# Another order of an attention step's work in the queues, and mixing products grouped by their rows

## The diff under test

It has two parts. In the list `ROUND`, the pieces are put into another order. On TensorE `tt` comes ahead of `score` part 3, and `score` part 0 of the step three ahead comes behind `val` part 2. On VectorE the order of the attention pieces themselves stays as it was, but the gaps fall elsewhere among them: `loc` part 0 is queued right behind the scan and ahead of the last gap (one round earlier in the list, for the same step), `loc` parts 1 and 2 stand ahead of the first gap, `loc` part 3 ahead of the second, and `e` part 1 ahead of the third. ScalarE's order is unchanged. In `mixd`, the four products of 128 rows are issued first and the four of 32 rows behind them; only the first product of the bank carries the start flag and only the last the stop flag.

```diff
-ROUND = [("sig", 2, 0), ("val", -1, 3), ("loc", 1, 0), ("xc", 0, 0), ("xt", 0, 0), ("gap", 0, 0), ("loc", 1, 1),
-         ("loc", 1, 2), ("score", 2, 1), ("score", 2, 2), ("gap", 0, 1), ("loc", 1, 3), ("val", 0, 0), ("e", 0, 0),
-         ("loc", 1, 4), ("sig", 2, 1), ("sig", 2, 2), ("gap", 0, 2), ("score", 2, 3), ("tt", 1, 0), ("sig", 2, 3),
-         ("e", 0, 1), ("val", 0, 1), ("score", 3, 0), ("e", 0, 2), ("e", 0, 3), ("scan", 1, 0), ("val", 0, 2),
-         ("gap", 0, 3)]
+ROUND = [("sig", 2, 0), ("val", -1, 3), ("xc", 0, 0), ("loc", 1, 1), ("xt", 0, 0), ("loc", 1, 2), ("gap", 0, 0),
+         ("score", 2, 1), ("loc", 1, 3), ("score", 2, 2), ("gap", 0, 1), ("e", 0, 0), ("loc", 1, 4), ("val", 0, 0),
+         ("sig", 2, 1), ("sig", 2, 2), ("e", 0, 1), ("gap", 0, 2), ("tt", 1, 0), ("sig", 2, 3), ("e", 0, 2),
+         ("score", 2, 3), ("val", 0, 1), ("e", 0, 3), ("scan", 1, 0), ("val", 0, 2), ("score", 3, 0),
+         ("loc", 2, 0), ("gap", 0, 3)]
...
                     lo, hi = 32 * (m % 8 // 2), 32 * (m % 8 // 2) + 32
-                    for gi in range(4):
-                        ch = slice(gi * 128, (gi + 1) * 128)
-                        e0.matmul(bank[:, ch], lhsT=uT[m % 2][:, ch], rhs=MM[:, ch], start=True, stop=False)
+                    chs = [slice(gi * 128, (gi + 1) * 128) for gi in range(4)]
+                    for gi, ch in enumerate(chs):
+                        e0.matmul(bank[:, ch], lhsT=uT[m % 2][:, ch], rhs=MM[:, ch], start=(gi == 0), stop=False)
+                    for gi, ch in enumerate(chs):
                         inst = e0.matmul(bank[:, ch], lhsT=uH[1 - m // 8][lo:hi, ch], rhs=MH[lo:hi, m % 2, ch],
-                                         start=False, stop=True)
+                                         start=False, stop=(gi == 3))
                     inst.then_inc(s_bg, 1)
```

## What the kernel has to compute

```python
hn = rms_norm(h, g_mix_pre)
proj = hn @ w_in                        # (2, 8192, 1024) @ (1024, 2048)
u, q, k, v = split(proj)                # 512 each; 8 heads of 64
y_pool = pool_mixer(u)                  # trailing means over 2, 4, 8, 16 tokens minus the token, then a 128x128 map
# stick-breaking attention, strictly causal
z = q @ k.T * 64**-0.5
a = sigmoid(z) * exp(sum of log_sigmoid(-z) over the keys between s and t)
o = a @ v
y_sb = rms_norm(o) * g_sb
h = h + rms_norm(concat([y_pool, y_sb]) @ w_out)
h = h + rms_norm(sqrelu(rms_norm(h) @ w_up) @ w_down)
h = h + sigmoid(h @ w_gate) * rms_norm(p @ w_ple)
```

## The kernel as it stood

| | |
|---|---|
| median of 3 runs | 1700.97 us (1700.90 to 1701.19) |
| span of the profiled execution, slowest core | 1696.9 us (the cores: 1691.0 to 1696.9) |
| busy over the span | TensorE 1538.1 us, VectorE 1174.5, ScalarE 1028.7, GpSimd 339.5 |
| 100 to 200 us, busy | TensorE 91.8 us, VectorE 76.4, ScalarE 70.5 |
| 500 to 600 us, busy | TensorE 88.1 us, VectorE 94.8, ScalarE 85.6; granted TensorE clock 0.92 |
| 900 to 1000 us, busy | TensorE 93.4 us, VectorE 81.3, ScalarE 79.1; granted TensorE clock 0.90 |
| 1200 to 1690 us, busy | TensorE 486.2 us, VectorE 209.0, ScalarE 161.2 |

### One profiled run, no edit

One profiled execution on the slowest core, in us unless ns is written; L12 is line 12 of the kernel. 1 busy time (PEld: TensorE's weight loads), 2 busy tenths in 40 slices (PEclk: granted clock), 3 DMA queues, 4 the chain that ended last, 5 costly groups with the idle time before them and its releaser, 6 DMA issues.

```text
span 1696.9 us, 40814 instructions; the slowest of 8 cores (1691.0 to 1696.9 us)
## 1 busy us (share of the span) xinstructions
PE 1538.1 (91%) x14472; PEld 850.5 (50%) x14472; DVE 1174.5 (69%) x1946; ACT 1028.7 (61%) x1457; POOL 339.5 (20%) x521
## 2 busy tenths in 40 slices
PE   4998999998898898978879999699999999999997
PEld 2544444443444443434434434466666666666664
DVE  3357788989999999999998877634444444444344
ACT  4567778878888887878787877423333333333332
POOL 2112221322333313323332111201010011101010
PEclk9999999999999899999979988699999999999999
DMA  8973333253242324232255344272222222222221
GB/s 229 213 168 80 79 72 86 79 95 86 60 72 65 77 47 85 47 59 34 35 119 124 80 136 133 97 198 83 71 71 85 71 90 95 83 71 80 76 77 51
DMA packets 94789, 155.20 MB, mean 91 GB/s; under 512 B 22528, under 2 KB 65152, under 8 KB 92544
## 3 DMA queue, kind: packets, MB, share of 16 engines
q1 hardware_dynamic: 72768, 109.71, 20.3%
q0 software_dynamic: 21824, 42.87, 16.0%
HBM read 182.80 MB, written 29.39 MB: 125 GB/s over the span
## 4 chain that ended last, share of the span: by engine, by line
PE 72%; DVE 8%; issue 8%; ACT 8%; DMA 2%; POOL 1%; SPq 1%; DVEq 0%; ACTq 0%; POOLq 0%
PE BG L1324 14%; PE Z L1338 13%; PE PX L1297 7%; PE Z L1223 7%; PE BG L1087 5%; PE BG L1074 5%; ACT FT L1547 4%; PE PX L1364 3%; PE PX L1041 3%; DVE MS L1754 2%; PE BG L1149 2%; PE PX L1256 2%; PE PX L1262 2%; PE Z L1216 2%; PE BG L1101 1%
## 5 line engine op out<-in xcount | busy, mean ns | idle before, releaser
L1547 ACT ACTIVATE FT<-Z 128x1024 f16<-128x1024 f32 x576 | 570.8, 1030 | 137.1 <-PE PX L1297 83.6
L1297 PE MATMUL PX<-FT,BIG 128*64 128x256 f16 x2304 | 246.6, 300 | 16.7 <-DVE FT L1769 5.7
L1324 PEld LDWEIGHTS BG<-MS,BIG 128*128 128x128 bf16 x4096 | 241.0, 98 | 27.6 <-issue 1.4
L1324 PE MATMUL BG<-MS,BIG 128*128 128x128 bf16 x4096 | 251.8, 220 | 1.1 <-DVE MS L1706 1.1
L1613 ACT ACTIVATE MS<-BG 128x512 f32<-128x512 f32 x128 | 76.5, 598 | 287.4 <-PE BG L1324 286.8
L1223 PE MATMUL Z<-MS,BIG 64*128 64x256 bf16 x2304 | 218.5, 284 | 27.1 <-ACT FT L1547 26.5
L956 POOL COPY MS<-MS 128x4 f16<-128x4 f16 x112 | 116.6, 1041 | 568.0 <-DVE MS L1754 567.8
L1754 DVE TENSOR_TENSOR_SCAN MS<-PX,MS 128x520 f16<-128x520 f16 x144 | 178.0, 1236 | 51.3 <-PE PX L1256 49.2
L1297 PEld LDWEIGHTS PX<-FT,BIG 128*64 128x64 f16 x2304 | 113.2, 114 | 146.4 <-issue 128.9
L1840 DVE TENSOR_TENSOR FT<-MS 128x512 bf16<-128x512 f32 x64 | 44.3, 693 | 187.7 <-ACT MS L1613 187.7
L1223 PEld LDWEIGHTS Z<-MS,BIG 64*128 64x128 bf16 x2304 | 87.9, 96 | 148.2 <-issue 126.0
(11 more groups left out here) (181 smaller groups left out, 2310.9 us busy)
## 6 DMA issues: line engine op xcount, KB each, us to landing
BIG<-xkp SPq DMA_DIRECT2D x64, 512.0 KB, 4.7
FT<-g_post SPq DMA_DIRECT2D x47, 512.0 KB, 4.1
wuscr<-w_up POOLq DMA_DIRECT2D x32, 256.0 KB, 4.9
wdscr<-w_down POOLq DMA_DIRECT2D x32, 256.0 KB, 4.4
BIG<-wuscr SPq DMA_DIRECT2D x2, 4096.0 KB, 18.4
BIG<-wdscr SPq DMA_DIRECT2D x2, 4096.0 KB, 20.3
BIG<-xtp POOLq DMA_DIRECT2D x14, 512.0 KB, 9.4
XT<-xtp POOLq DMA_DIRECT2D x14, 512.0 KB, 8.9
```

Source lines behind the costliest of these rows:

```text
L1297: inst = e0.matmul(OB[lo:hi, :], lhsT=FVP[pr][:, at + lo:at + hi], rhs=F[k % 3][:, slot, hh * 256:(hh + 1) * 256], start=(t == 0 and part ...
L1324: inst = e0.matmul(BG[r % 2][:, i * 128:(i + 1) * 128], lhsT=WUP[:, kc, (4 * q + i) * 128:(4 * q + i + 1) * 128], rhs=hnT[b % 2][:, kc, :] ...
L1547: e0.activation(out=F[k % 3][:, 1 + 2 * a:3 + 2 * a, :].rearrange("p j (h t) -> p j h t", h=2), in_=Z[n % 2][:, :].rearrange("p (h j t) -> ...
```

## Measured

Change in run time: -1.5%.

The changed kernel took 1675.31 us (median of 4 runs, 1672.64 to 1677.45) against 1700.93 us for the kernel before beside it: ratio 0.985, 95% interval 0.9833 to 0.9867. That is 25.6 us faster, more than twice the 11 us of the forecast, and outside its range of 1679 to 1701 us.

What follows compares the result with a forecast made beforehand. VectorE (500 to 600 us) and TensorE (900 to 1000 us) were taken to bound the attention part. About 6 us from the queue order and 5 from the mixing products made 11: 1701 - 11 = 1690 us, range 1679 to 1701.

Steps and rivals of the forecast that it cites:

- Which engine limits where: Attention part: VectorE busy 94.8 of 100 us at 500 to 600 us, TensorE 93.4 at 900 to 1000 us.
- The grouping: Mixing products: a set needs about 0.6 us in place of 1.3, 11 us of TensorE; about 5 us kept.
- The queue order: Scans waiting for `tt`: 41 waits of about 0.3 us saved, half lost to new waits, about 6 us.
- The later evictions: Fill banks' evictions later in VectorE's queue: removes short waits but holds a bank longer; no size given.
- The strongest way to the other side: Next step's score behind `val` part 2 delays sigmoid and carry copy: 22 us, 1712 us; slower by over 0.2% 0.10.

## Afterwards

### Why the prediction had the direction and missed the size

**The main cause.** TensorE pays about 0.10 to 0.12 us each time it passes between products of different row or column extent, and the change removes 313 of 1738 such passages in the attention part. Two runs show what they are worth. Grouping the mixing products alone removes 96 of them and gained 12 us. Interleaving ten products in 141 steps of the changed kernel adds 282 passages, and it became 14 us slower (0.9932 of before in place of 0.985; 9.7 us by the medians). So about half of the 25.6 us comes back with 282 of the passages. The other half is not divided: from scan 24 to 84 the eight cores took 391.9 us before, 382.7 after and 387.6 with the passages added, with more TensorE work than before (351.4 us busy against 346.7), but the granted clock there was also higher than before (0.973 against 0.962). Cores at the same granted clock, 0.96, took 391.3 and 392.1 us before, 383.7 to 384.7 after and 390.5 with the passages added.

**Which engine limits where was right.** The forecast took VectorE as the limit in the middle and TensorE near 900 to 1060 us. From scan 84 to 112, with VectorE 98% busy, the change gained nothing (169.1 and 169.4 us); from scan 112 to 143, where TensorE leads, it gained 13.8 us (218.3 to 204.5 on core 5; 10.7 on average over the cores).

**The grouping: mechanism right, what is kept mis-sized.** The forecast read from the starts of the alternating products (0.16 us apart) and of four transposes (0.40 us together) that a set would need 0.6 us in place of 1.3, 11 us in all. It needs 0.66 us in place of 1.27, so 9.8 us in all. It then supposed that 5 of the 11 us would be kept. The grouping alone gave 0.993 of before, 12 us: TensorE was 12.2 us less busy between scans 112 and 143 and the stretch 10.8 us shorter on core 5, 12.3 on average. Nothing of the saving was lost. Where TensorE is busy 93% of the time and VectorE 81%, there was no ground for halving it.

**The queue order: the step that failed.** The forecast priced this part by the scan's waits alone, 41 waits of 0.3 us with half lost, 6 us. The new order alone, with the mixing products as before, gave 0.9882 of before, 20 us. What was left out is that the two moves on TensorE also take 217 changes of extent away: `tt` joins the projections ahead of it, and `val` parts 1 and 2 become one row. The forecast had the price of such a change in hand, from the mixing products, and applied it only there. The scan's idle time did fall, from 51.3 to 27.1 us, by twice the 12 us that were assumed before halving, but it isn't the measure: the new order with `tt` left behind its score kept the scan's wait for `tt` at 54.1 us (49.2 before) and ran at 0.9932 of before, within the intervals as fast as the one with `tt` moved and only the other move left out (0.9924, wait 34.3 us). Both remove the same number of changes, 108 and 109.

**The later evictions were undervalued.** The forecast gave VectorE's moves (the gaps, where banks are moved out, fall later in its queue) no price of their own. Alone they gave 0.9973 of before, 5 us, and TensorE's moves alone 0.9963, 6 us; both together 20 us. The two parts depend on each other; no run here shows through which wait.

**The strongest way to the other side did not come.** It was that the next step's score, 0.33 us later behind `val` part 2, delays sigmoid and carry copy and costs 22 us. The new order with that move and without the one of `tt` ran at 0.9932 of before, against 0.9973 for VectorE's moves alone, so beside VectorE's moves this move gains. A trace of the fear is to be seen only with VectorE's queue as before, where the stretch from scan 84 to 112 grew from 169.1 to 171.1 us (168.9 to 171.1 on average over the cores).

**What stays open.** What the order gains beside the passages, through which waits, and whether it raises the granted clock; and why VectorE's moves let more of TensorE's saving through. At the rate of the run with 282 passages added, the 217 that the order saves should bring 217 x 14 / 282 = 11 us; TensorE's moves brought 15 us on top of VectorE's (0.9973 to 0.9882), and the difference is within the intervals. Open is also why the added passages cost nothing from scan 112 to 143, where TensorE leads (206.1 us without them and 203.4 with them, average of the cores), while the grouping, which removes its 96 there, took 12.3 us out of the same stretch.

### What to carry to other kernels

Count on TensorE how often the queue passes between products of different extent (rows, columns of the weights), measure one such passage from the distance of two starts, and multiply before pricing any reordering: a move that is meant to shorten a wait can be worth more for the neighbours it joins. Count in the estimate only what the limiting engine of that stretch keeps: of the grouping all was kept where TensorE leads, and where VectorE is full the change gained nothing. This is a first estimate and no rule, since passages put back cost nothing where TensorE leads and 2.5 us where VectorE is full. Two halves of a reordering on two engines should be tried together, since here 6 and 5 us alone were 20 us together. And compare stretches over all cores, and at the same granted clock: on one core here the change seemed to gain 12.5 us in the middle stretch, where the average core gained 9.2.

### What the runs showed of the hardware

- A passage between extents costs 0.10 to 0.12 us of TensorE by the distances of starts, whether between 128x128 and 32x128 (four products in 0.33 us and not 0.22), 64x128 and 128x64 (two value products in 0.23 us and not 0.11), or 128x64 and 128x128 (again 0.23 and not 0.11); 120 added passages cost 14.0 us of busy time on core 5 and 10.7 us on average over the cores, 0.09 us each.
- Without a passage, products of 128 columns follow each other after about 0.055 us (four transposes in 0.22 us), with 32 rows as with 128 rows: the two fours of a grouped mixing set each took 0.33 us with their passage.
